# RWKV-7 layer: decay sums before the key projection, per-key products inside it, first block inverses beside the value projection

**Trace summary.** One profiled execution on the slowest core, in us unless ns is written; L12 is line 12 of the kernel. 1 busy time (PEld: TensorE's weight loads), 2 busy tenths in 40 slices (PEclk: granted clock), 3 DMA queues, 4 the chain that ended last, 5 costly groups with the idle time before them and its releaser, 6 DMA issues. The chain is left out here.

```text
span 1808.8 us, 24935 instructions
## 1 busy us (share of the span) xinstructions
PE 1588.1 (88%) x10512; PEld 796.0 (44%) x10512; DVE 631.3 (35%) x1151; ACT 353.4 (20%) x636; POOL 194.1 (11%) x218
## 2 busy tenths in 40 slices
PE   6999999877996899999489998769995958999992
PEld 3444444656443333333234444568894423333330
DVE  4313000365005311211461577754325643122124
ACT  1012111234001111111350222321231111111111
POOL 0000000042000100100200004310111101001002
PEclk9999999989998899999699998866896979999996
DMA  4334331020114899998332110000003048999975
GB/s 174 139 118 161 139 128 47 1 94 1 46 47 187 339 424 427 428 419 328 128 140 93 47 47 23 2 1 1 2 2 116 24 170 346 424 427 427 426 310 186
DMA packets 59857, 316.02 MB, mean 175 GB/s; under 512 B 5136, under 2 KB 5264, under 8 KB 47120
## 3 DMA queue, kind: packets, MB, share of 16 engines
q1 hardware_dynamic: 40912, 262.68, 36.0%
q0 software_dynamic: 10992, 38.28, 5.5%
q10 hardware_dynamic: 7888, 14.13, 2.2%
HBM read 307.21 MB, written 33.03 MB: 188 GB/s over the span
## 5 line engine op out<-in xcount | busy, mean ns | idle before, releaser
L1106 PE MATMUL bank<-arena 128*32 128x512 f32 x3072 | 334.7, 595 | 1.7 <-DVE arena L1229 1.7
L437 PE MATMUL bank<-arena 128*128 128x512 f32 x512 | 222.1, 592 | 0.0
L1106 PEld LDWEIGHTS bank<-arena 128*32 128x32 f32 x3072 | 100.1, 110 | 232.8 <-issue 232.8
L1394 PE MATMUL bank<-arena 128*128 128x512 f32 (+1 forms) x448 | 194.1, 606 | 1.4 <-ACT arena L1483 1.4
L1135 PE MATMUL bank<-arena 128*32 128x512 f32 x1536 | 171.4, 594 | 0.0
L1291 DVE TENSOR_TENSOR arena<-arena,bank 64x512 f32<-64x512 f32 x48 | 33.1, 691 | 384.2 <-ACT arena L1160 384.2
L437 PEld LDWEIGHTS bank<-arena 128*128 128x128 f32 x512 | 96.3, 190 | 117.5 <-issue 117.5
L1311 POOL DMA_INDIRECT arena<-token_rows,index x60 | 56.9, 948 | 736.3 <-DVE index L1225 724.1
L1394 PEld LDWEIGHTS bank<-arena 128*128 128x128 f32 (+1 forms) x448 | 84.5, 194 | 105.8 <-issue 101.6
L904 PE MATMUL bank<-arena 128*128 128x512 f32 x256 | 110.5, 593 | 1.8 <-ACT arena L920 1.8
L1135 PEld LDWEIGHTS bank<-arena 128*32 128x32 f32 x1536 | 46.6, 110 | 97.1 <-issue 95.7
(11 more groups left out here) (333 smaller groups left out, 1844.8 us busy)
## 6 DMA issues: line engine op xcount, KB each, us to landing
arena<-in_moe_w SPq DMA_DIRECT2D x108, 2048.0 KB
arena<-in_w_in_e SPq DMA_DIRECT2D x11, 2048.0 KB, 9.1
slot_rows<-zero POOLq DMA_DIRECT2D x27, 512.0 KB, 5.7
slot_rows<-arena ACTq DMA_DIRECT2D x64, 192.0 KB, 13.3
arena<-in_w_out_e SPq DMA_DIRECT2D x4, 2048.0 KB, 8.6
token_rows<-arena SPq DMA_DIRECT2D x8, 512.0 KB, 2.6
arena<-in_rw_wr SPq DMA_DIRECT2D x2, 2048.0 KB, 12.8
arena<-in_rw_wk SPq DMA_DIRECT2D x2, 2048.0 KB, 7.9
```

The source lines that it names most:

```text
L437: mm = nc.tensor.matmul(bank[:, 0:width], ut[:, kk, m * P:(m + 1) * P], w[:, kk, 0:width], start=kk == 0, stop=kk == KD - 1)
L1106: mm = nc.tensor.matmul(bank[H[s]][band * BAND:(band + 1) * BAND, :], b["xt"][:, s, kk, half, e * BAND:(e + 1) * BAND], b["w13"][:, k, ban ...
L1394: mm = nc.tensor.matmul(t.bank[i % BANKS][0:rows, :], left, right, start=n == 0, stop=n == len(pairs) - 1)
```

**Starting point.**

| | before |
|---|---|
| time, median of 3 | 1808.53 us (1807.19 to 1816.1) |
| the profiled execution's time, and its span | 1810.63 us, span 1808.8 us |
| PE busy | 1588.1 us, 88% of the span |
| DVE, ACT, POOL busy | 631.3, 353.4, 194.1 us |
| projection phase: first matmul to the scan's first | 912.3 to 1151.1 us |
| scan: from its first matmul to its first step's right side | 1151.1 to 1190.9 us |

**Reference program.**

```python
def rwkv7_layer(u, mu, w_r, w_k, w_v, w_o, w0, w1, w2, a0, a1, a2, g1, g2, k_k, k_a, r_k, lnx_w, lnx_b):
    xx = jnp.pad(u, ((0, 0), (1, 0), (0, 0)))[:, :S] - u
    xr, xw, xk, xv, xa, xg = [u + xx * mu[j] for j in range(6)]
    r, k, v = xr @ w_r, xk @ w_k, xv @ w_v
    w_log = -jax.nn.softplus(-(w0 + jnp.tanh(xw @ w1) @ w2)) - 0.5
    decay = jnp.exp(-jnp.exp(w_log))
    a = jax.nn.sigmoid(a0 + (xa @ a1) @ a2)
    g = jax.nn.sigmoid(xg @ g1) @ g2
    kk = (k * k_k).reshape(Bsz, S, H, N)
    kk = kk * lax.rsqrt(jnp.maximum(jnp.sum(kk * kk, axis=-1, keepdims=True), 1e-24))
    k = k * (1.0 + (a - 1.0) * k_a)
    aa, bb = -kk, kk * a
    def step(state, inp):
        sa = jnp.einsum('bhij,bhj->bhi', state, aa_t)
        state = state * w_t[:, :, None, :] + sa[..., None] * bb_t[:, :, None, :] + v_t[..., None] * k_t[:, :, None, :]
        return state, jnp.einsum('bhij,bhj->bhi', state, r_t)
    ...
```

**Patch.** The running sums of the decay are formed in place in `sigma` for all blocks, before VectorE mixes the gate's input. The exponentials read the running sums themselves, one call for each chunk, with the chunk's middle value as bias; the third, shifted one is read from the second at an offset of one token. The normalised key and the products of each block follow each other inside the key projection, with the square root and the exponentials of each block on ScalarE. The last mixed input (for v) is scaled on ScalarE. The products for the diagonal blocks of batch 0 are placed after the fourth value group, and their elimination on VectorE behind the last products, within the projection phase, which has five PSUM banks for its groups instead of six. In the scan the joins of step 0 are interleaved with the transposes, and batch 1 is eliminated in smaller groups between the masks.

```diff
...
-    BANKS, SUM, BONUS = 6, 6, 7
+    BANKS, SUM, BONUS = 5, 6, 7
+    DIAG = (5, 6)
+    EXPS = 2 * NT + 1
...
                 for n, (left, right) in enumerate(pairs):
+                    if n == 4 and between is not None:
+                        key_sums(between)
                     mm = nc.tensor.matmul(t.bank[i % BANKS][0:rows, :], left, right, start=n == 0, stop=n == len(pairs) - 1)
                 mm.then_inc(s_pe, 1)
 
...
-                group(K0_ + b, P, [(t.ring[slot][:, k_, (b % 4) * P:(b % 4 + 1) * P], xj[0][:, k_, :]) for k_ in range(KD)])
-                if b:
-                    key_sums(b - 1)
+                group(K0_ + b, P, [(t.ring[slot][:, k_, (b % 4) * P:(b % 4 + 1) * P], xj[0][:, k_, :]) for k_ in range(KD)],
+                      between=b - 1 if b else None)
+                if b >= 3:
+                    bonus(b - 3)
...
-                group(V0_ + n, P, [(xj[1][:, k_, m * P:(m + 1) * P], t.ring[slot][:, k_, :]) for k_ in range(KD)])
-                if n == 0:
-                    key_sums(KD - 1)
-                if n >= 2:
-                    bonus(n - 2)
+                group(V0_ + n, P, [(xj[1][:, k_, m * P:(m + 1) * P], t.ring[slot][:, k_, :]) for k_ in range(KD)],
+                      between=KD - 1 if n == 0 else None)
+                if n in (0, 2, 3):
+                    bonus(KD - 3 + (0, None, 1, 2)[n])
+                if n == 3:
+                    pe.wait_ge(s_k2, 2 * KD)
+                    pe.wait_ge(s_out, 2 * KD)
+                    first.products(sigma, ag, 0, DIAG)
...
-                if half == 0:
-                    bonus(KD - 2)
-            bonus(KD - 1)
...
+            def decays(b):
+                pinv, pt = tmp["pinv"][:, b % 2], tmp["pt"][:, b % 2]
+                if b >= 2:
+                    act.wait_ge(s_out, 2 * (b - 1))
+                    act.wait_ge(s_k2, 2 * (b - 1))
+                for m in range(NT):
+                    at = slice(b * NT + m, b * NT + m + 1)
+                    nc.scalar.activation(pinv[:, m, :], sigma[:, b, m * P:(m + 1) * P], ACT.Exp, bias=keep["up"][:, at], scale=-LOG_DECAY).then_inc(s_p, 1)
+                for m in range(NT):
+                    at = slice(b * NT + m, b * NT + m + 1)
+                    nc.scalar.activation(pt[:, m, 1:], sigma[:, b, m * P:(m + 1) * P], ACT.Exp, bias=keep["down"][:, at], scale=LOG_DECAY).then_inc(s_p, 1)
+                nc.scalar.activation(pt[:, :, 0:1], keep["mid"][:, b, :].unsqueeze(2), ACT.Exp, scale=-LOG_DECAY).then_inc(s_p, 1)
...
+            act.wait_ge(s_pe, G1 + 2)
+            for b in range(KD):
+                col = order[5] * KD + b
+                nc.scalar.activation(xj[1][:, b, :], ut[:, b, :], ACT.Copy, scale=keep["one_minus_mu"][:, col:col + 1]).then_inc(s_scaled, 1)
...
+                if b == 1:
+                    act.wait_ge(s_d, 4)
+                    act.wait_ge(s_xj, KD * 6)
                 if b:
                     key_root(b - 1)
+                    decays(b - 1)
             key_root(KD - 1)
-            for b in range(KD):
-                act.wait_ge(s_d, 2 * (b + 1))
-                if b >= 2:
-                    act.wait_ge(s_out, 2 * (b - 1))
-                    act.wait_ge(s_k2, 2 * (b - 1))
-                for name, src, sign in (("pinv", "d1", -1.0), ("pt", "d1", 1.0), ("pb", "d2", 1.0)):
-                    nc.scalar.activation(tmp[name][:, b % 2], tmp[src][:, b % 2], ACT.Exp, scale=sign * LOG_DECAY).then_inc(s_p, 1)
-                half, m = divmod(b, NT)
-                evacuate(V0_ + b, v[:, m, half * HALF:(half + 1) * HALF], ACT.Copy)
+            decays(KD - 1)
+            act.wait_ge(s_p, EXPS * KD)
             for name in ("mid", "end"):
                 nc.scalar.activation(keep[name], keep[name], ACT.Exp, scale=LOG_DECAY).then_inc(s_ends, 1)
+            for n in range(2 * NT):
+                half, m = divmod(n, NT)
+                evacuate(V0_ + n, v[:, m, half * HALF:(half + 1) * HALF], ACT.Copy)
+                if n == NT:
+                    first.evacuate(act, DIAG)
...
+            def sums():
+                for b in range(KD):
+                    dve.wait_ge(s_ev, UP + 2 * b + 1)
+                    for m in range(NT):
+                        part = sigma[:, b, m * P:(m + 1) * P]
+                        ch.add(nc.vector.tensor_tensor_scan(part, ones, part, 0.0, ALU.mult, ALU.add))
+                ch.wait()
+                by_chunk = sigma.rearrange("p b (m n) -> p b m n", m=NT)
+                ch.link(nc.vector.tensor_copy(keep["mid"].unsqueeze(3), by_chunk[:, :, :, MID:MID + 1]))
+                flat = lambda ap: ap.rearrange("p b m -> p (b m)")
+                nc.vector.tensor_tensor(keep["end"].unsqueeze(3), by_chunk[:, :, :, P - 1:P], keep["mid"].unsqueeze(3), ALU.subtract).then_inc(s_d, 1)
+                nc.vector.tensor_scalar(keep["up"], flat(keep["mid"]), LOG_DECAY, None, ALU.mult).then_inc(s_d, 1)
+                nc.vector.tensor_scalar(keep["down"], flat(keep["mid"]), -LOG_DECAY, None, ALU.mult).then_inc(s_d, 1)
+                dve.wait_ge(s_d, 3)
+                dve.sem_inc(s_d, 1)
+
             for j, which in enumerate(order):
                 if j < 2:
                     continue
+                if j == 3:
+                    sums()
                 dve.wait_ge(s_pe, last_use[j - 2] + 1)
-                for b in range(KD):
-                    col = which * KD + b
-                    dst = xj[j % 2][:, b, :]
-                    ch.add(nc.vector.tensor_scalar(dst, ut[:, b, :], one[:, col:col + 1], None, ALU.mult))
-                ch.wait()
+                if j < 5:
...
+                    if j == 5:
+                        dve.wait_ge(s_scaled, 2 * KD + b + 1)
                     nc.vector.scalar_tensor_tensor(out=dst, in0=ut[:, b, 0:SEQ - 1], scalar=mu[:, col:col + 1], in1=dst,
                                                    op0=ALU.mult, op1=ALU.add).then_inc(s_xj, 1)
...
             def products(b):
-                pinv, pb = (tmp[n][:, b % 2].rearrange("p m n -> p (m n)") for n in ("pinv", "pb"))
-                k2, x = tmp["k2"][:, b % 2], tmp["x"][:, b % 2]
-                if b >= 2:
-                    dve.wait_ge(s_bon, b - 1)
+                by_chunk = lambda ap: ap.rearrange("p (m n) -> p m n", m=NT)
+                pinv, pt = (tmp[n][:, b % 2] for n in ("pinv", "pt"))
+                k2, x = tmp["k2"][:, b % 2], tmp["x"][:, b % 3]
+                if b >= 3:
+                    dve.wait_ge(s_bon, b - 2)
 
                 ch.link(nc.vector.tensor_scalar(k2, ag[:, b, :], 1.0, t.col("ka")[:, b:b + 1], ALU.subtract, ALU.mult))
                 ch.link(nc.vector.scalar_tensor_tensor(out=k2, in0=k2, scalar=1.0, in1=k[:, b, :], op0=ALU.add, op1=ALU.mult))
                 nc.vector.scalar_tensor_tensor(out=x, in0=r[:, b, :], scalar=t.col("rk")[:, b:b + 1], in1=k2, op0=ALU.mult,
                                                op1=ALU.mult).then_inc(s_rk, 1)
-                dve.wait_ge(s_p, 3 * (b + 1))
-                nc.vector.tensor_tensor(k[:, b, :], k2, pinv, ALU.mult).then_inc(s_k2, 1)
-                dve.wait_ge(s_d, 2 * (b + 1))
-                nc.vector.scalar_tensor_tensor(out=sigma[:, b, :], in0=kkn[:, b, :], scalar=-1.0, in1=pb, op0=ALU.mult,
+                dve.wait_ge(s_p, EXPS * (b + 1))
+                nc.vector.tensor_tensor(by_chunk(k[:, b, :]), by_chunk(k2), pinv, ALU.mult).then_inc(s_k2, 1)
+                nc.vector.scalar_tensor_tensor(out=by_chunk(sigma[:, b, :]), in0=by_chunk(kkn[:, b, :]), scalar=-1.0, in1=pt[:, :, 0:P], op0=ALU.mult,
                                                op1=ALU.mult).then_inc(s_k2, 1)
 
             for b in range(KD):
-                sums(b)
-                if b:
-                    products(b - 1)
-            products(KD - 1)
-
+                key_inverse(b)
+                products(b)
...
             nc.vector.tensor_copy(keep["bonus"], t.bank[BONUS][:, 0:NT * W_HEADS])
+            dve.wait_ge(s_k2, 2 * KD)
+            dve.wait_ge(s_out, 2 * KD)
+            first.begin(dve)
+            for c0 in range(B32 - 1):
+                first.eliminate(c0)
+            first.finish(0)
...
-                nc.gpsimd.tensor_tensor(r[:, b, :], r[:, b, :], pt, ALU.mult).then_inc(s_out, 1)
+                nc.gpsimd.tensor_tensor(by_chunk, by_chunk, pt, ALU.mult).then_inc(s_out, 1)
...
+B32 = 32
+
+
+class Diagonal:
+
+    def __init__(self, t, tag, u):
+        self.t, self.u = t, u
+        self.s_product, self.s_evacuated = t.semaphore(f"{tag}_diagonal"), t.semaphore(f"{tag}_diagonal_evacuated")
+        self.s_step, self.s_solved = t.semaphore(f"{tag}_elimination"), t.semaphore(f"{tag}_solved")
+        self.turned, self.solved = (u[n].rearrange("p (c n) -> p c n", c=B32) for n in ("turned", "solved"))
+
+    def products(self, sigma, ag, batch, banks):
+        t = self.t
+        for m2 in range(2):
...
```

(238 more changed lines are left out.)

**Effect.** Run time went down by 2.8%.

The changed kernel takes 1761.22 us (median of 4, 1757.5 to 1763.29) against 1810.43 us of the kernel before (median of 4) on the same chip: ratio 0.9723, 95% interval 0.969 to 0.9756, 49 us less. The profiled execution took 1763.24 us with a span of 1761.4 us.

A forecast was written before the change was run, and what follows sets the result against it. The prediction took the scan's start to be bound by VectorE, with TensorE idle 12.2 us for batch 0's inverses. Its terms, 17 + 4 + 3 = 24 us saved, gave 1785 us, range 1765 to 1803.

The forecast's parts named there:

- The scan's start: Ahead of the scan's first step: transposes, joins and batch 1's products need about 23 us instead of 39.8, about 17 saved.
- The projections end when they did: Projection phase: key products stretched by some 12 us, value groups run freely and give that back, end time about unchanged.
- The 12 us forecast: Key projection: key products stretched by some 12 us, as VectorE needs 10.3 us per key against 7.7 us of matmuls.
- A key takes VectorE 10.3 us: Key projection: some 10.3 us of VectorE per key: reciprocal 3.35, products about 4.4, the rest floors, roots and waits.
- The rival: Key projection: ScalarE's two table changes per key on VectorE's path, 14 us per key, phase 35 us later, 1820 us; slower 0.07.
- The waits between the steps: Scan: batch 1 in smaller groups takes back most of step 1's 3.6 us wait and like ones, about 4 us.
- The clock: Scan's first steps, at a grant of about 0.7: fewer waits could bring the rise earlier, counted as 3 us.

**Why the prediction was right in kind and too small.**

The prediction was 1785 us, with a range down to 1765 us: 17 us saved at the scan's start, 4 us of waits between the steps and 3 us of clock. The changed kernel took 1761.2 us. The main cause of the outcome is the part of the change that was counted least: the elimination of batch 1 (the block inverses that are needed from step 4 on) in small groups between the masks of the scan's steps, so that a mask, VectorE's multiplication that the next step's right side needs, no longer stands in line behind ten columns of elimination. Alone in the kernel before it brings 30.2 us of the 49; taken out of the changed kernel it costs 31.7 us.

- *The scan's start, 17 us forecast.* Right. The first right side comes 20.2 us after the scan's first matmul instead of 39.8 us, 19.6 us less.
- *The projections end when they did.* Right in time (1152.0 against 1151.1 us), but not by the forecast's sum alone. As forecast, VectorE's work for each key stretches the key products: from the first key's sums on TensorE to the last's it is 65.2 us instead of 54.1 us, 11 us more, and the value and gate products, which VectorE no longer holds up, give that back. (The 12 us forecast do not follow from its own figures: 10.3 less 7.7 us is 21 us over eight keys. It came near because a key took less and TensorE waited only for six of them.) Two terms were left out, each put at nothing, and they cancel by luck. With the inverse of batch 0 left in the scan, the scan starts at 1142.4 us instead of 1152.0 us: the new order gives back some 9 us more than it takes. The moved products spend that: 6.7 us among the value groups, most of it a pause in which TensorE waits for nothing that the profile shows, and 29.3 instead of 27.6 us in the four value groups behind, which begin at a grant of 0.51 (1111 to 1114 us); the 1 us left lies ahead of the keys. The moved elimination costs TensorE nothing that shows: it is done at 1150.8 us, and the gap ahead of the scan's first matmul is 2.39 us with it and without.

```profile
1110.30 0.71 PE L1662 MATMUL bank<-arena 64*32 64x32 f32 x59 [4.24 <-issue]
1110.94 29.43 PE L1399 MATMUL bank<-arena 128*128 128x512 f32 x64
```

- *A key takes VectorE 10.3 us.* 9.67 us. Below, VectorE's timeline of one key after, to the next reciprocal.

```profile
1048.13 3.35 DVE L1593 RECIPROCAL arena<-arena 128x512 f32<-128x512 f32 x1 [0.70 <-ACT arena L1480]
...
1054.83 1.67 DVE L1612 SCALAR_TENSOR_TENSOR arena<-arena 128x512 f32<-128x512 f32 x1
1056.42 0.68 DVE L1591 TENSOR_SCALAR arena<-bank 128x512 f32<-128x512 f32 x1
1057.80 3.35 DVE L1593 RECIPROCAL arena<-arena 128x512 f32<-128x512 f32 x1 [0.70 <-ACT arena L1480]
```

- *The rival, two table changes on VectorE's path for each key.* It did not come about. ScalarE loads each table in 1.28 us, but the one for the root is loaded before the wait for VectorE ends, so VectorE waits 0.70 us for the root, as in the loop before:

```profile
1053.52 1.28 ACT L1480 ACT_TABLE_LOAD   x1
1057.13 0.63 ACT L1480 ACTIVATE arena<-arena 128x512 f32<-128x512 f32 x1 [2.33 <-DVE arena L1591]
1057.78 1.28 ACT L1489 ACT_TABLE_LOAD   x1
1059.08 1.28 ACT L1489 ACTIVATE arena<-arena,layer 128x128 f32<-128x128 f32 x4
```

- *The waits between the steps, 4 us.* The first failed term. One such wait of 3.6 us was read and "like ones" hardly counted; the trace of before has three, ahead of the right sides of steps 1, 2 and 3: 3.61 + 3.61 + 2.31 = 9.5 us. The first, of 3.61 us, ends at 1218.94 us; below, the other two and step 4's right side, which has none. In the changed kernel all three are gone.

```profile
1246.61 0.49 PE L1744 MATMUL bank<-zero,arena 128*128 128x128 f32 x2 [3.61 <-DVE arena L1908]
...
1275.88 0.79 PE L1744 MATMUL bank<-zero,arena 128*128 128x128 f32 x2 [2.31 <-DVE arena L1908]
...
1302.34 0.49 PE L1744 MATMUL bank<-zero,arena 128*128 128x128 f32 x2
```

- *The clock, "a gamble", 3 us.* The second failed term, and the large one: of the 31.6 us that the steps 0 to 3 lose, 9.5 are the waits, and 22 us are left for the clock, 0.6 us in step 0 and 6.6, 7.6 and 7.3 us in the three steps behind a wait. The step that failed was to count on one rise of the clock that fewer waits might bring somewhat earlier, although a step at full grant had been read as 8 us shorter. In the trace before the clock falls anew at each wait: full at the end of a step, half behind the wait for 15 to 18 us. When a single late mask was put into the changed kernel, one wait of 4.1 us made the step behind it 25.2 instead of 17.5 us long, with the same matmuls and no wait inside, and the time rose by 10.6 us. A short wait here costs itself and about twice as much again in clock.

The page "TensorE: Matmul & The Clock Gate" of the Trainium skill (section "HAM oscillation — how this bites in real kernels") describes a kernel that waits in every turn of its loop and starts each next burst at half clock. The traces agree: half clock behind waits of 2.3 to 4.1 us, in three steps of the kernel before and at the places where an experiment put them. The shortest of them are below the waits of 3 to 5 us of the kernel that the Trainium skill describes there.

**What to carry to other kernels.**

When a dense engine waits a few microseconds in each turn of a loop, look at the granted clock in slices of a few microseconds before pricing the wait: if it is full before each wait and half after, the wait is worth more than its length, here about three times (4.1 us of wait cost 12 us in the steps). Work of another engine that shares such a loop is best cut into pieces that fit its idle time between the results that the dense engine needs, those results first. Work moved ahead into a busy phase has a price there: here the inverse took some 20 us off the scan's start and put 9.5 us on the projections, and these ended when they did only because the new order had freed about as much.

**What the runs showed of the hardware that was not expected.**

- The way back to a full clock was long in the scan: with one mask put late, TensorE was busy without a break from 1200.64 us, and the grant stayed at half until about 1217.7 us, 17 us later. Behind the moved products, among the value groups of 128x512 matmuls, it was 0.51 from 1111 to 1114 us and 1.00 from 1116 us on. What makes the difference is not shown.
- The changed kernel still pays in step 0: the grant falls at about 1169 us, behind a pause of 2.04 us within the products for batch 1, and is full again at about 1186 us; step 0 takes 23.80 us where the steps 1 to 3 take 17.5 to 19.4 us. No run takes this pause away.

```profile
1167.91 1.00 PE L1662 MATMUL bank<-arena 64*32 64x32 f32 x94 [2.04 <-issue]
```

- A batch of 256 small matmul records (64x32) keeps TensorE busy for 2.8 us in a stretch of 7 us among the value groups, at a full grant; for 4.24 us of it the engine waits for nothing that the profile shows. The cause of that pause is open.
- A change between the tables for root and exponential costs ScalarE 1.28 us of load, and the activation behind it starts 1.30 us after the load did. The page "ScalarE: Activation LUTs" of the Trainium skill (section "What ACT_TABLE_LOAD costs") gives about 1.28 us for the load and about 1.38 us more for a drain; the rows of ScalarE above show the load alone.
